# Moving the memory key/value projection from the mixing block into the delta rule, as plain fp32 products in bursts of eight

**Profiler page.** The page is one execution under the profiler, slowest core; times in us unless marked ns, Lnnn a source line. Parts: engine busy times, 40 slices in busy tenths (PEclk is TensorE's granted clock), DMA queues, the critical chain, the costliest instruction groups (busy, mean ns, idle before and its releaser), DMA issues. The chain is left out here.

```text
span 2765.6 us, 53441 instructions
## 1 busy us (share of the span) xinstructions
PE 2623.4 (95%) x22226; PEld 2432.9 (88%) x22226; DVE 1292.0 (47%) x2186; ACT 859.8 (31%) x1606; POOL 701.6 (25%) x554
## 2 busy tenths in 40 slices
PE   8999999999888896999979999999999999999997
PEld 7999999998867774666678999988999999999996
DVE  6999989413134346556543443243233324224233
ACT  5333111112223334777743132043221120220222
POOL 2222222223144331122115224101522222222222
PEclk9999999999968897999999999999999999999998
DMA  5122363332286636445235441152111111111112
GB/s 189 47 69 55 101 108 93 94 93 78 71 281 217 217 126 222 138 150 166 93 144 180 134 162 47 61 198 92 46 46 47 46 46 46 45 42 45 46 46 71
DMA packets 149348, 290.38 MB, mean 105 GB/s; under 512 B 28356, under 2 KB 97160, under 8 KB 146354
## 3 DMA queue, kind: packets, MB, share of 16 engines
q1 hardware_dynamic: 137586, 255.49, 29.2%
q0 software_dynamic: 11520, 31.47, 3.6%
HBM read 245.94 MB, written 51.93 MB: 108 GB/s over the span
## 5 line engine op out<-in xcount | busy, mean ns | idle before, releaser
L147 POOL TENSOR_TENSOR mlp_w_low<-mlp_w_raw,mlp_w_high 128x1024 fp32r<-128x1024 f32 x72 | 173.6, 2411 | 649.4 <-ACT mlp_w_high L143 649.4
L373 PE MATMUL in_psum<-x_high,in_w_high 128*128 128x352 f32 x1416 | 266.1, 330 | 21.4 <-DVE x_low L568 11.4
L147 POOL TENSOR_TENSOR in_w_low<-in_w_raw,in_w_high 128x1024 fp32r<-128x1024 f32 x59 | 147.3, 2497 | 545.4 <-ACT in_w_high L143 545.4
L143 ACT ACTIVATE mlp_w_high<-mlp_w_raw 128x1024 fp32r<-128x1024 f32 x72 | 76.4, 1061 | 621.5 <-PE mlp_psum L2893 621.5
L2893 PE MATMUL mlp_psum<-mlp_in,mlp_w_high 128*128 128x352 f32 x1536 | 264.9, 324 | 0.0
L373 PEld LDWEIGHTS in_psum<-x_high,in_w_high 128*128 128x128 f32 x1416 | 236.9, 191 | 29.6 <-issue 15.1
L373 PE MATMUL in_psum<-x_low,in_w_high 128*128 128x352 f32 x1416 | 259.5, 325 | 0.0
L373 PE MATMUL in_psum<-x_high,in_w_low 128*128 128x352 f32 x1416 | 259.0, 324 | 0.0
L2893 PEld LDWEIGHTS mlp_psum<-mlp_in,mlp_w_high 128*128 128x128 f32 x1536 | 251.2, 189 | 0.2
L373 PEld LDWEIGHTS in_psum<-x_low,in_w_high 128*128 128x128 f32 x1416 | 235.5, 190 | 0.0
L373 PEld LDWEIGHTS in_psum<-x_high,in_w_low 128*128 128x128 f32 x1416 | 234.7, 189 | 0.0
(11 more groups left out here) (496 smaller groups left out, 4430.0 us busy)
## 6 DMA issues: line engine op xcount, KB each, us to landing
mlp_w_raw<-in_w_mlp SPq DMA_DIRECT2D x64, 512.0 KB, 3.5
in_w_raw<-in_w_in SPq DMA_DIRECT2D x59, 512.0 KB, 4.2
gdnp_page_ring<-in_cache_cmp POOLq DMA_DIRECT2D x128, 128.0 KB, 5.0
gdnp_page_ring<-in_cache_cmp SPq DMA_DIRECT2D x128, 128.0 KB, 5.5
u_scratch<-stage SPq DMA_DIRECT2D x28, 528.0 KB, 5.2
aux<-u_scratch SPq DMA_DIRECT2D x24, 528.0 KB, 4.0
nsa_ring<-in_cache_slc SPq DMA_DIRECT2D x90, 128.0 KB, 4.0
nsa_ring<-in_cache_slc POOLq DMA_DIRECT2D x70, 128.0 KB, 3.6
```

Of the source, the lines that this page charges most:

```text
L143: act.activation(self.high[:, i % 2, 0:k * P], self.raw[:, i % 2, 0:k * P], ACT.Copy).then_inc(self.rounded, 1)
L147: self.nc.gpsimd.tensor_tensor(self.low[:, i % 2, 0:k * P], self.raw[:, i % 2, 0:k * P], self.high[:, i % 2, 0:k * P].bitcast(F32), ALU.su ...
L373: return mm(psum[:, e % 2, n, 0:WN], w[:, i % 2, c * P:(c + 1) * P], a[:, c, n * WN:(n + 1) * WN], start=x == 0 and c == 0, stop=x == 2 an ...
```

**Starting point.**

| | us |
|---|---|
| three runs | 2763.08, 2771.37, 2772.17 |
| median of them | 2771.37 |
| profiled execution, span | 2765.6 |
| `delta_rule` in it | about 775 to 1060 |
| `mix_and_query` in it | about 1411 to 1810 |
| memory tiles in it | 1470.3 to 1527.5 |

**Task.**

```python
y = parallel_mixers(rmsnorm(x))      # conv module, gated delta rule, sparse attention, gates, w_o
x = x + y
mem_kv = stack([mem_prompt @ w_xk, mem_prompt @ w_xv])       # 256 memory tokens x 1024, two 1024 x 1024 weights
x = x + cross_attn(rmsnorm(x), mem_kv[0], mem_kv[1], w_xq, w_xo)
x = x + relu(rmsnorm(x) @ w_ff1)**2 @ w_ff2
# mem_kv is also an output of the kernel
```

**Modification.** The 16 memory tiles leave the list of `mix_and_query`, with the 1 MB load, the splitting of the memory, the copies and the stores. `high_of_branch` and `low_of_branch` 8 to 11 now sit at the branch tiles 8 to 11.

In `delta_rule` a new PE function `project` forms the same tiles from plain fp32 operands: 8 products of 128 x 128 by 128 x 256 for a tile, 128 products in all. Each of the tiles t = 1 to 7 calls it twice: **place one**, behind `decayed_keys(t - 1)` and ahead of `level_xy(t, 1)`, forms memory tile 2t - 2; **place two**, behind `compress(t, 3)` and ahead of `level_y(t, 5)`, forms memory tile 2t - 1. Memory tiles 14 and 15 follow as 16 products ahead of `sample_turn`. The weights come as plain 512 KB loads into two slots (`load_mem`), requested by SP at step 2 (for place two of the same tile) and at step 5 (for place one of the next). ACT copies a finished tile out of PSUM (`keep_mem`), SP stores it (`store_mem`) just ahead of the next weight load. The PSUM banks R0 and R1 of the state steps become one bank R, and the freed bank M takes the memory tiles in two halves. The 2 MB state load moves from the head of the stage to behind the last compress, because it now shares its place with the page ring. The memory itself (1 MB) is loaded at t = 0.

The core of the diff:

```diff
@@ delta_rule, SP
-            sp.dma_start(state_s[:, :, :, :], t_dram["state_gdn"]).then_inc(state_in, 16)
+            def load_mem(m):
+                if 0 <= m < MEM_TILES:
+                    if m >= 2:
+                        sp.wait_ge(mem_mm, m - 1)
+                    sp.dma_start(mem_w[:, m % 2, :], t_dram["w_mem"][m]).then_inc(mem_w_in[m % 2], 16)
+            def store_mem(m):
+                if 0 <= m < MEM_TILES:
+                    sp.wait_ge(mem_kept, m + 1)
+                    sp.dma_start(mem_dram[m], mem_out[:, m % 2, :]).then_inc(mem_stored[m % 2], 16)
...
+                if t == 0:
+                    sp.dma_start(mem_in[:, :, :], t_dram["mem"].rearrange("c p n -> p c n")).then_inc(mem_landed, 16)
+                for step in range(t * STEPS + RING, (t + 1) * STEPS + RING):
+                    k = step - t * STEPS - RING
+                    if k == 2:
+                        store_mem(2 * (t - MEM_FIRST) - 1)
+                        load_mem(2 * (t + 1 - MEM_FIRST) - 1)
+                    if k == 5:
+                        store_mem(2 * (t - MEM_FIRST))
+                        load_mem(2 * (t + 1 - MEM_FIRST))
+                    if step >= NB * STEPS:
+                        continue
                     load_pages(sp, step, (0, 1), pages_in)
...
+            sp.wait_ge(cmp_mm, NB * STEPS)
+            sp.dma_start(state_s[:, :, :, :], t_dram["state_gdn"]).then_inc(state_in, 16)
+            load_mem(MEM_TILES - 1)
+            store_mem(2 * (NT - MEM_FIRST) - 1)
@@ delta_rule, PE
+            def project(units):
+                for unit in units:
+                    m, c = divmod(unit, CHUNKS)
+                    if unit == 0:
+                        pe.wait_ge(mem_landed, 16)
+                    if c == 0:
+                        pe.wait_ge(mem_w_in[m % 2], 16 * (m // 2 + 1))
+                        if m:
+                            pe.wait_ge(mem_kept, m)
+                    last = mm(mem_bank(m), mem_w[:, m % 2, c * P:(c + 1) * P], mem_in[:, c, :], start=c == 0, stop=c == CHUNKS - 1)
+                    if c == CHUNKS - 1:
+                        last.then_inc(mem_mm, 1)
...
+                more(0, CHUNKS)
                 level_xy(t, 1)
...
                 compress(t, 3)
+                more(CHUNKS, CHUNKS)
                 level_y(t, 5)
...
             for h in range(2):
                 sample_state(h)
+            project(range(rest, MEM_TILES * CHUNKS))
             sample_turn()
@@ delta_rule, ACT
+            def keep_mem(m):
+                if 0 <= m < MEM_TILES:
+                    act.wait_ge(mem_mm, m + 1)
+                    if m >= 2:
+                        act.wait_ge(mem_stored[m % 2], 16 * (m // 2))
+                    act.activation(mem_out[:, m % 2, :], mem_bank(m), ACT.Copy).then_inc(mem_kept, 1)
...
                 row_decay(t + 1)
+                keep_mem(2 * (t - MEM_FIRST) - 1)
                 keep_y(t, 1)
...
                 keep_y(t, 4)
+                keep_mem(2 * (t - MEM_FIRST))
                 keep_y(t, 5)
@@ mix_and_query
-    order += [("mem", m, t["w_mem"][m], CHUNKS) for m in range(16)]
...
-            sp.wait_ge(branch_split, 2)
-            sp.dma_start(mem, t["mem"].rearrange("c p n -> p c n")).then_inc(mem_in, 16)
             load(2)
             load(3)
```

More of the change, by code:

```diff
@@ L670, in _, with delta_rule @@
                     pass
-def delta_rule(nc, t_dram, u, by_tile, by_token, ones, ident, norm_g, out, state_out, state_s_out, spread, pages, kct, vc, conv, spill, kv, kvp, early, space):
+def delta_rule(nc, t_dram, u, by_tile, by_token, ones, ident, norm_g, out, state_out, state_s_out, spread, pages, kct, vc, conv, spill, kv, kvp, early, space, mem_dram):
     H, C, LV = GH, 32, 5
@@ L829, in _ @@
                 sp.dma_start(state_s_out[:, :, h, :], state_s[:, :, h, :]).then_inc(sent, 16)
+            for m in range(2 * (NT - MEM_FIRST), MEM_TILES):
+                store_mem(m)
             sp.wait_ge(sent, 16 * (2 + H))
@@ L832, in _ @@
             sp.wait_ge(prompt_in, 16 * 4)
+            for s in range(2):
+                sp.wait_ge(mem_stored[s], 16 * (MEM_TILES // 2))
         @block.tensor
@@ L1077, in _ @@
                 behind = t >= 1
+                at = 2 * CHUNKS * (t - MEM_FIRST)
+                more = (lambda k, n=1: project(range(at + k, at + k + n))) if t >= MEM_FIRST else (lambda k, n=1: None)
                 level_y(t, 0)
@@ L1199, in keep_values @@
                 act.wait_ge(p1_mm, t + 1)
-                act.activation(vn[:, :, :], full(R0), ACT.Copy).then_inc(vn_ready, 1)
+                act.activation(vn[:, :, :], full(R), ACT.Copy).then_inc(vn_ready, 1)
             def keep_output(t):
@@ L1256, in _ @@
             keep_past(NT - 1)
+            keep_mem(2 * (NT - MEM_FIRST) - 1)
             keep_y(NT, 1)
@@ L1269, in _ @@
             roots(EARLY, NT + 1 - EARLY, NT + 1)
+            for m in range(2 * (NT - MEM_FIRST), MEM_TILES):
+                keep_mem(m)
         @block.gpsimd
@@ L2575, in mix_and_query @@
         x_in = [sem(f"x_in{s}") for s in range(4)]
-        mem_stored = [sem(f"mem_stored{s}") for s in range(4)]
         keys_in = sem("keys_in")
@@ L2687, in _ @@
                     pe.wait_ge(branch_split, 4 * (c // 8 + 1))
-                if kind == "mem" and c == 0:
-                    pe.wait_ge(mem_split, 1)
-                for n in range(1 if kind == "mem" else SPLIT):
+                for n in range(SPLIT):
                     for x in range(3):
@@ L3051, in decoder_layer @@
                 delta_rule(nc, t, u, by_tile, by_token, ones, ident, norm_g[:, 0:1], branches[:, 2], o["gdn_p"], o["gdn_s"],
-                           (rows, toeplitz), pages, kct, vc, branches[:, 1], spill[0], kv, kvp, early, at)
+                           (rows, toeplitz), pages, kct, vc, branches[:, 1], spill[0], kv, kvp, early, at, o["mem"])
                 sparse(nc, t, u, kv, toeplitz, ident, by_token, branches[:, 0], branches[:, 2], spill[1], kvp, at + 4 * 4 * W, pages, kct, vc,
```

80 lines of the change are left out of this document (32 added, 48 removed).

**Estimate beforehand.** PE, busy 95% of the span, was taken as the bound. The terms summed to +28.1 us on the profile's 2765.6, giving 2793.7; with 5.8 us for the runs' higher median the forecast was 2799, range 2750 to 2830.

**After the run.** Run time went up by 1.1%.

The changed kernel is slower: 2800.76 us in the median of four runs (2792.24 to 2805.09), against 2771.77 us in four runs of the kernel before. The ratio is 1.011 with a 95% interval of 1.009 to 1.0129. That is 29 us, where 28.1 had been forecast. The profiled execution has a span of 2790.6 us, 25.0 us more than the one of before. Rows and windows are always of one execution, whose time can lie some us off the median of its kernel's runs (here 2792.24 against 2800.76).

What follows compares the result with a forecast made beforehand.

Steps and rivals of the forecast that it cites:

- case A: Delta rule: weights 3 to 7 us late in each tile, clock term 5 to 15; 2786 to 2821, chance 61%.
- Mixing block: Mixing block: the 57.2 us stretch of memory tiles goes, with 2.8 us of the wait at its head; -60.0 us.
- Bursts: Delta rule: fourteen bursts of eight plain fp32 products, 3.5 us each at the full clock; +48.6 us.
- Half clock in bursts: Delta rule: bursts run partly at half rate, +5 us at place one and +10 behind the wait at place two.
- Weights late: Place two: weights requested behind the page loads land late, 4.5 us of wait in each of seven tiles; +31.5 us.
- Page waits and clock elsewhere: Delta rule: 6 us of page waits go, and 3 us of half rate around the longest; -9 us.
- rival E: Delta rule: dense bursts keep the clock at 2.4 GHz, so the 26.6 us lost come back; 2732, chance 4%.
- The end: End of the delta rule: memory tiles 14 and 15 cost 7 us where PE was idle 5.95 us; +2 us.
- Rival D: Delta rule: SP's queue becomes the bound through four added transfers a tile, PE waits 11 us each; 2842, chance 12%.
- Place one without a wait: Place one: weights requested half a tile ahead, so a 9.5 us landing is covered and costs no wait.
- Rival C: Place two: weights on time if they land below 4.1 us, no wait and no clock term; 2758, chance 10%.

Runs made afterwards that it cites:

- early_two: Changed kernel with place two's weights requested at step 6 of the tile before and two of eight products per memory tile: 2739.23 us, ratio 0.9894.
- swap_bias: Changed kernel with the store and weight load for place two put ahead of step 1's bias transfer, not behind it: 2761.07 us, ratio 0.9972.

**Why the prediction was right in its sum, and where its steps missed.**

The time fell into case A, 2786 to 2821, and within 2 us of the 2799 forecast. The mechanism that decided, weights that come late at place two in every tile, was foreseen. That the sum came so close is luck: the waits and the half clock cost 17.7 us more than forecast, and the rest of the stage gave back 17.7 us more and the end 3.6. By the profile the terms below add up to 23.7 of the 25.0 us between the two executions. (The whole range was said to leave out a little of A's top; 2750 to 2830 takes in all of A.)

- **Mixing block**: -60.0 forecast, -60.8 measured. Right; 1.16 us of the wait at the head is left, for ACT's rounding.
- **Bursts**: 3.5 us each forecast, 3.62 by the record where the clock was up. Right, and the price is that of the three products it replaces.
- **Half clock in bursts**: +5 at place one and +10 at place two forecast. The 14 bursts took 68.8 us, 20.2 more than 48.6. Place one paid 4.9, as forecast, in two of its seven bursts. Place two paid 15.4: all seven of its bursts ran partly at 0.50 (5.41 to 6.16 us), not three.
- **Weights late**: +31.5 forecast, 44.0 measured, of which 1.8 are at place one. The way there was right: request about 2.3 us behind the compress, wait at place two in each tile. What was mis-sized is the landing. I took 4.5 us of wait because traffic would thin out; the load behind the bias took 9.3 to 10.6 us, in every tile, and the wait was 6 us. `kv_prompt` did stand for it, with the same pair of late steps out of sixteen. But the reason was the bias ahead of it and not the stage, as its 4.4 us in the changed kernel show.
- **Page waits and clock elsewhere**: -9 forecast. This step failed. It counted the page waits and the half rate around the longest of them; the stage gained 84.5 us in all (291.2 to 375.7 from its first product to its last), of which 68.8 are bursts, 44.0 waits, -1.6 the end, so the rest is -26.7. Outside the bursts PE's busy time fell from 215.8 to 193.9 us (270.71 less 68.8 and the last two bursts' 8.0), and outside the waits at L910 its idle time from 28.1 to 15.0: the clock stayed up through most of the tile behind a burst, and gaps closed. That is rival E's mechanism, to which I gave 4% as a case apart; it came together with A. The pair with resident weights shows it without any wait for weights: clock 0.93 with eight products, 0.89 with two, idle time 16.3 against 22.5 us.
- **The end**: +2 forecast, -1.6 measured (13.4 us from `sample_state` on, where it was 15.1). The two bursts filled the idle 5.95 us, and `sample_turn` behind them took 0.60 us and not 1.12.
- **Rival D** fell: SP waits 111.5 us for PE. That SP's queue had 1 us of slack in a tile was a misreading of the earlier trace rows: the other time of SP was holds of transfers, and these did not add up as I had priced them: the weight loads held SP 0.4 us each but for two, and not 1.87. What ends such holds I did not test.
- **Place one without a wait**: right in six of seven tiles, with 1.8 us in tile 1. But the cover is thin: in early_two, where the tile is shorter, the weights of place one are late by 17.3 us in six waits.
- **Rival C** had the deciding point about right: with landings of 4.0 to 5.8 us at place two (swap_bias) the kernel is faster than before; its 2758 compares with 2761.07 there and 2751 with early requests.

The Trainium skill, "TensorE: Matmul & The Clock Gate", Part 1, has both halves of what the clock did: sustained activity releases it, and a wait for data ahead of each piece of work throttles it again. The rows agree, with 0.50 behind the wait and 1.00 behind the burst.

Not settled: what keeps the clock at 0.86 in the kernel without the projection, where page waits are 1.5 us; whether pairs beat bursts; and whether a bias transfer of another shape would hold up nothing, as no run changed its shape.

**What to carry to other kernels.**

Price a moved piece of work by where its operands are requested: 49 us hung on one transfer's place in a queue, and putting its request a few lines earlier turned a loss of 1.1% into a gain of 0.6%. A transfer directly behind one like the bias spread should be priced by a row that stands there too, and one ahead of it by one that doesn't. Where a landing is far longer than others of its size, look at when its sixteen steps came: two late ones point at the transfer ahead, and not at the traffic as a whole. Dense work put into a stage whose clock keeps falling can cost less than its sum, here two thirds to four fifths.

**What the runs showed of the hardware.**

The same 512 KB load took 10.6 us directly behind the bias spread and 4.0 us directly ahead of it, with the same kind of traffic around; at step 5, mostly 12 us or more behind a bias, it took 5.5 to 7.0. Behind the bias fourteen of its sixteen semaphore steps came at 4.0 to 5.3 us and two at 10.3 and 10.6. After a wait of 7 us with the granted clock down, a burst of 16 records took 5.72 us in place of 3.62, and the clock was at 1.00 in the 32 us behind it.
